# A hybrid diffusion backbone: the first modulation and the first input projection taken in two halves of the features

**Trace summary.** The page is one execution under the profiler, slowest core; times in us unless marked ns, Lnnn a source line. Parts: engine busy times, 40 slices in busy tenths (PEclk is TensorE's granted clock), DMA queues, the critical chain, the costliest instruction groups (busy, mean ns, idle before and its releaser), DMA issues.

```text
span 1696.8 us, 19511 instructions
## 1 busy us (share of the span) xinstructions
PE 1614.4 (95%) x7452; PEld 1270.2 (75%) x7452; DVE 1294.5 (76%) x1733; ACT 893.1 (53%) x1019; POOL 14.2 (1%) x30
## 2 busy tenths in 40 slices
PE   5999899899999999998989999999999999999996
PEld 2785657778888887785687778787887878788774
DVE  3844563797777765765668998898988889898897
ACT  3324173331222122444657776777777776777774
POOL 1000000000000000000000000000000000000000
PEclk8999999899999999999889999999999999999999
DMA  9225511354355643222148999899999999899982
GB/s 391 84 75 195 223 51 50 129 223 151 147 198 199 232 163 126 86 109 93 50 166 318 354 348 346 322 364 352 362 351 347 349 355 350 337 354 364 355 342 98
DMA packets 55971, 403.43 MB, mean 238 GB/s; under 512 B 6416, under 2 KB 6448, under 8 KB 8768
## 3 DMA queue, kind: packets, MB, share of 16 engines
q1 hardware_dynamic: 53712, 387.47, 60.0%
q0 software_dynamic: 2160, 14.63, 2.3%
HBM read 401.03 MB, written 1.05 MB: 237 GB/s over the span
## 4 chain that ended last, share of the span: by engine, by line
PE 74%; DVE 16%; ACT 5%; issue 3%; DMA 1%; SPq 0%; DVEq 0%; ACTq 0%
PE PS L443 20%; PE PS L445 19%; PE PS L444 19%; DVE w_lo L2275 6%; ACT w_hi L1493 3%; PE PS L751 2%; DVE arena L1634 1%; DVE w_lo L1621 1%; PE PS L1004 1%; PE PS L776 1%; PE PS L453 1%; DVE XT L1994 1%; PE PS L763 1%; PE PS L727 1%; DMA arena<-in_ada 1%
## 5 line engine op out<-in xcount | busy, mean ns | idle before, releaser
L2275 DVE TENSOR_TENSOR w_lo<-arena,w_hi 128x2048 fp32r<-128x2048 f32 x132 | 301.7, 2291 | 43.8 <-ACT w_hi L1493 43.8
L2275 DVE TENSOR_TENSOR w_lo<-raw,w_hi 128x2048 fp32r<-128x2048 f32 x129 | 295.1, 2291 | 32.7 <-ACT w_hi L1493 32.3
L1493 ACT CAST w_hi<-arena 128x2048 fp32r<-128x2048 f32 x132 | 251.6, 1910 | 46.9 <-PE PS L445 46.9
L1493 ACT CAST w_hi<-raw 128x2048 fp32r<-128x2048 f32 x129 | 246.9, 1917 | 44.2 <-PE PS L445 44.2
L443 PE MATMUL PS<-hT_hi,w_hi 128*128 128x512 f32 (+1 forms) x576 | 216.3, 376 | 8.4 <-DVE hT_lo L1767 7.0
L444 PE MATMUL PS<-hT_lo,w_hi 128*128 128x512 f32 (+1 forms) x576 | 213.8, 371 | 0.0
L445 PE MATMUL PS<-hT_hi,w_lo 128*128 128x512 f32 (+1 forms) x576 | 213.7, 371 | 0.0
L443 PE MATMUL PS<-w_hi,hT_hi 128*128 128x512 f32 (+1 forms) x448 | 178.5, 398 | 1.0 <-DVE w_lo L1621 0.6
L445 PE MATMUL PS<-w_hi,hT_lo 128*128 128x512 f32 (+1 forms) x448 | 174.6, 390 | 0.0
L444 PE MATMUL PS<-w_lo,hT_hi 128*128 128x512 f32 (+1 forms) x448 | 173.6, 387 | 0.0
L1621 DVE TENSOR_TENSOR w_lo<-raw,w_hi 128x2048 fp32r<-128x2048 f32 (+1 forms) x54 | 122.4, 2266 | 28.1 <-ACT w_hi L1123 28.0
(11 more groups left out here) (320 smaller groups left out, 2519.3 us busy)
## 6 DMA issues: line engine op xcount, KB each, us to landing
raw<-in_moe SPq DMA_DIRECT2D x132, 1024.0 KB, 5.4
arena<-in_moe SPq DMA_DIRECT2D x132, 1024.0 KB, 5.5
raw<-in_ffn SPq DMA_DIRECT2D x33, 1024.0 KB, 4.8
raw<-in_dot SPq DMA_DIRECT2D x28, 1024.0 KB, 4.8
raw<-in_ada SPq DMA_DIRECT2D x17, 1024.0 KB, 6.4
raw<-in_out SPq DMA_DIRECT2D x8, 1024.0 KB, 4.9
raw<-in_inb SPq DMA_DIRECT2D x8, 960.0 KB, 4.8
raw<-in_ina SPq DMA_DIRECT2D x5, 1024.0 KB, 5.1
```

Of the source, the lines that this page charges most:

```text
L1493: nc.scalar.copy(w_hi[:, x_slot(j), :], x_raw(n)).then_inc(x_hi, 1)
L2275: v.tensor_tensor(w_lo[:, x_slot(j), :], x_raw(NGR * (i % 2) + j), w_hi[:, x_slot(j), :].bitcast(F32), ALU.subtract).then_inc(x_lo, 1)
```

**Timings so far.**

- time, median of 3 runs (lowest to highest): 1696.27 us (1693.96 to 1698.13)
- the profiled execution's own time: 1698.63 us
- its span in the profile: 1696.8 us
- TensorE busy: 1614.4 us, 95% of the span
- VectorE busy: 1294.5 us, 76%
- ScalarE busy: 893.1 us, 53%
- weights and inputs read: 401 MB, mean 237 GB/s

**Reference program.**

```
mod = split(silu(c) @ w_ada + b_ada, 6)                 # 6 vectors of 1024
h   = rmsnorm(x, norm1_g) * (1 + mod[1]) + mod[0]       # every feature needs its scale and its shift
u   = h @ w_in                                          # 1024 -> 1696 columns: Hyena 768, pooling 256, latent attention 672
x   = x + mod[2] * (concat(hyena(u), pool(u), attention(u)) @ w_out)
x   = x + mod[5] * channel_mix(rmsnorm(x, norm2_g) * (1 + mod[4]) + mod[3])
```

**Modification.** The first stage of layer 0 is done in two halves of 512 features. TensorE makes groups 0 and 2 (shift and scale of features 0 to 511), and `norm` runs for k = 0 to 3. The projection goes over k for four column blocks (ct 0 to 3) at once. The w_ada groups 1 and 3 and their turns are placed inside it: half granules after k = 0, k = 1 and k = 2, the turn of group 1 after k = 2, the turn of group 3 inside k = 3, behind ct = 1. Then `norm` and the projection go on with k = 4 to 7, and ct = 4 and 5 follow one after the other. The stream's order is changed to match: w_ada 0, 1, 4, 5, then `ina` 0 and 1, then w_ada 2, 3, 6, 7, then `ina` 2. The first product of the filter network now stands after ct = 4 and the second after ct = 5; VectorE's and ScalarE's own lists keep them at ct = 2 and 4. The splits in `project_in` run one granule further ahead, and the `hyc` load waits for w_ada granule 7. Layer 1 keeps two column blocks in its loop over k; PSUM banks are given by number where the order needs it.

```diff
@@ -95,12 +95,12 @@
 
-    plan = [("ada", 0, i) for i in range(2 * BEFORE - 2)]
+    plan = [("ada", 0, i) for i in (0, 1, 4, 5)]
     for l in range(DEPTH):
-        plan.append(("ina", l, 0))
+        plan += [("ina", l, i) for i in range(2)]
         if l == 0:
-            plan += [("ada", 0, i) for i in range(2 * BEFORE - 2, 2 * BEFORE)]
-        plan += [("ina", l, i) for i in range(1, 3)]
+            plan += [("ada", 0, i) for i in (2, 3, 6, 7)]
+        plan.append(("ina", l, 2))
         plan += [("inb", l, i) for i in range(4)]
@@ -459,7 +459,7 @@
                     eng.wait_ge(act_done, after("cpad"))
-                    state["plain"] = bank(f"ada 0 {n}", {9: 6}.get(n))
+                    state["plain"] = bank(f"ada 0 {n}", {0: 0, 1: 6, 2: 1, 3: 1, 9: 6}.get(n))
                 group(0, n, half, state["plain"])
@@ -468,23 +468,21 @@
                 eng.wait_ge(act_done, after(f"row {l} {n}"))
-                o = bank(f"modT {l} {n}", 7 if n == 8 else None)
+                o = bank(f"modT {l} {n}", {0: 3, 1: 0, 2: 0, 3: 6, 8: 7}.get(n))
                 for j in range(4):
...
             def modulation():
-                for n in range(BEFORE):
-                    plain(n)
-                    if n == 1:
-                        eng.wait_ge(*loaded["start"])
-                        norm_sum(0, 1, (0, 1))
-                    if n == 2:
-                        norm_spread(0, 1, (0, 1))
-                    if n:
-                        turn(0, n - 1)
-                turn(0, BEFORE - 1)
+                plain(0)
+                eng.wait_ge(*loaded["start"])
+                norm_sum(0, 1, (0, 1))
+                plain_group(2, 0)
+                turn(0, 0)
+                plain_group(2, 1)
+                norm_spread(0, 1, (0, 1))
+                turn(0, 2)
 
@@ -532,7 +530,7 @@
                 eng.wait_ge(dve_done, after(f"ssum {l} {w}"))
-                o = bank(f"ss {l} {w}", (0 if l else 6) if w == 2 else 5 if l else None)
+                o = bank(f"ss {l} {w}", (0 if l else 6) if w == 2 else 5 if l else 2)
                 for t in tiles_of(streams):
@@ -540,7 +538,7 @@
 
-                o = bank(f"rs {l} {w}", 7 if w == 2 or l else None)
+                o = bank(f"rs {l} {w}", 7)
                 for t in tiles_of(streams):
@@ -549,35 +547,53 @@
                 sp = span(streams)
-                g = gindex[("ina", l, 0, 0)]
-                hi, lo = granule(g)
-                os = [bank(f"u {l} {ct}") for ct in range(2)]
+                first = 2 if l else 4
+                os, ws = [], []
                 for k in range(KD):
...
                         eng.wait_ge(dve_done, after(f"hT 0 1 {k} 0"))
-                    for ct in range(2):
-                        s = slice(256 * k + P * ct, 256 * k + P * ct + P)
-                        i = split3(os[ct][:, sp], hi[:, s], lo[:, s], hT_hi[:, k, sp], hT_lo[:, k, sp], k == 0, k == 7)
+                    for ct in range(first):
+                        g = gindex[("ina", l, ct // 2, 0)]
+                        if k == 0:
+                            ws.append(granule(g))
+                            os.append(bank(f"u {l} {ct}", ct if l else 2 + ct))
+                        s = slice(256 * k + P * (ct % 2), 256 * k + P * (ct % 2) + P)
+                        i = split3(os[ct][:, sp], ws[ct][0][:, s], ws[ct][1][:, s], hT_hi[:, k, sp], hT_lo[:, k, sp],
+                                   k == 0, k == 7)
                         if k == 7:
...
                             did(f"u {l} {ct}", f"used {g}")
-                for ct in range(2, 6):
+                        if l == 0 and k == 3 and ct == 1:
+                            turn(0, 3)
+                    if l == 0 and k == 0:
+                        plain_group(1, 0)
+                    if l == 0 and k == 1:
+                        plain_group(1, 1)
+                        plain_group(3, 0)
+                    if l == 0 and k == 2:
+                        plain_group(3, 1)
+                        turn(0, 1)
+                if l:
+                    state["next"] = 2
+                for ct in range(first, 6):
                     g = gindex[("ina", l, ct // 2, 0)]
                     hi, lo = granule(g)
-                    o = bank(f"u {l} {ct}")
+                    o = bank(f"u {l} {ct}", None if l else ct - 4)
                     for k in range(KD):
...
                     did(f"u {l} {ct}", f"used {g}")
-                    if l == 0 and ct in (2, 4):
-                        filters(0, 3 + (ct - 2) // 2)
+                    if l == 0:
+                        state["next"] = 2 + ct
+                        filters(0, ct - 1)
                 for b in range(2):
                     ts = own_tiles(l, b)
-                    os = {t: bank(f"B {l} {b} {t}", (6, 0, 1, 2, 3, 4)[2 * b + ts.index(t)] if l else None) for t in ts}
-                    if l:
-                        state["next"] = 5
+                    os = {t: bank(f"B {l} {b} {t}", (6, 0, 1, 2, 3, 4)[2 * b + ts.index(t)] if l else None if b else 2 + t)
+                          for t in ts}
+                    if l or b == 0:
+                        state["next"] = 5 if l else 6
                     for half in range(2):
@@ -1138,7 +1154,7 @@
                 if n:
-                    eng.wait_ge(pe_done, after(f"modT {l} {n - 1}"))
+                    eng.wait_ge(pe_done, after(f"modT {l} {({2: 0, 1: 2, 3: 1}).get(n, n - 1)}"))
                 nc.scalar.copy(rows[:, :], o).then_inc(act_done, 1)
@@ -1148,12 +1164,10 @@
                     square(0, 1, (0, 1), k)
-                for n in range(BEFORE):
-                    save_row(0, n)
-                    if n == 1:
-                        deviation(0, 1, (0, 1))
-                    if n == 2:
-                        upto(gindex[("ina", 0, 0, 0)])
+                save_row(0, 0)
+                deviation(0, 1, (0, 1))
+                save_row(0, 2)
+                upto(gindex[("ina", 0, 0, 0)])
 
@@ -1207,8 +1221,10 @@
 
-            def norm(l, w, streams):
-                for k in range(KD):
+            def norm(l, w, streams, ks=range(KD)):
+                for k in ks:
+                    if (l, w, k) == (0, 1, 1):
+                        upto(gindex[("ina", 0, 1, 0)])
                     for s in streams:
@@ -1220,7 +1236,7 @@
                 for ct in range(6):
-                    upto(ahead(gindex[("ina", l, 0, 0)], ct // 2 + 1 if ct < 5 else 4))
+                    upto(ahead(gindex[("ina", l, 0, 0)], (ct // 2 + 1 if ct < 5 else 4) if l else ct // 2 + 2))
                     eng.wait_ge(pe_done, after(f"u {l} {ct}"))
@@ -1561,7 +1577,11 @@
                     filters(1, 8)
-                norm(l, 1, streams)
+                if l == 0:
+                    norm(0, 1, streams, range(4))
+                    save_row(0, 1)
+                    save_row(0, 3)
+                norm(l, 1, streams, range(0 if l else 4, KD))
                 if l:
@@ -1654,21 +1674,20 @@
                 spread_inverse(0, 1, (0, 1))
-                for n in range(BEFORE):
-                    bias_mod(0, n)
-                    if n == 1:
-                        upto(gindex[("ina", 0, 0, 0)])
-                scales(0, 0)
-
-            def scales(l, w):
+                bias_mod(0, 0)
+                bias_mod(0, 2)
+                scales(0, 0, range(4))
+
+            def scales(l, w, ks=range(KD)):
 
...
                 for s in ((1,) if l and w else (0, 1)):
-                    v.scalar_tensor_tensor(out=gsc[:, l, w, :, s], in0=mod[:, l, 8 * j:8 * j + 8, s], scalar=1.0,
-                                           in1=par[:, l, g0:g0 + KD], op0=ALU.add, op1=ALU.mult).then_inc(dve_done, 1)
-                    did(f"gs {l} {w}")
+                    a, b = ks[0], ks[-1] + 1
+                    v.scalar_tensor_tensor(out=gsc[:, l, w, a:b, s], in0=mod[:, l, 8 * j + a:8 * j + b, s], scalar=1.0,
+                                           in1=par[:, l, g0 + a:g0 + b], op0=ALU.add, op1=ALU.mult).then_inc(dve_done, 1)
+                    did(f"gs {l} {w} {a}", f"gs {l} {w}")
 
@@ -1745,13 +1764,15 @@
 
-            def norm(l, w, streams):
+            def norm(l, w, streams, ks=range(KD)):
                 j = 3 * (w - 1)
                 rs = bank_of(f"rs {l} {w}")
-                eng.wait_ge(dve_done, after(f"gs {l} {w - 1}"))
-                for n in range(KD + 1):
+                eng.wait_ge(dve_done, after(f"gs {l} {w - 1} {ks[0]}"))
+                for n in range(ks[0], ks[-1] + 2):
                     k = n
-                    if k < KD:
+                    if (l, w) == (0, 1) and n in (1, 2):
+                        upto(gindex[("ina", 0, n - 1, 0)])
+                    if k <= ks[-1]:
                         for s in streams:
@@ -1759,7 +1780,7 @@
                     k = n - 1
-                    if k >= 0:
+                    if k >= ks[0]:
```

(9 more changed lines are left out.)

**Predicted.** TensorE, busy for 95% of the span, bounds the kernel, its start the DMA stream. Line 503, delayed 6.7 us by waits for the sines, carries that to the end: 1696.3 + 6.7 = 1703.0 us, range 1697.4 to 1707.0.

**Effect.** About level: a run takes 0.44% more time than it did.

The changed kernel takes 1705.62 us (median of 7 runs), the kernel before beside it 1698.10: ratio 1.0044, 95% interval 1.0034 to 1.0054, so 5.8 to 9.2 us slower. The profiled execution took 1703.95 us with a span of 1702.1; before it was 1698.63 and 1696.8, 5.3 less.

A forecast was written before the change was run, and what follows sets the result against it.

The forecast's parts named there:

- The earlier start: Layer 0's first projection: normalizing from groups 0 and 2 alone starts it at 33.2, 6.7 us earlier.
- What stands inside: TensorE, first projection to group 3's turn: matmuls, four half granules and two turns take 18.0 us, to 51.2.
- The seam: Between k = 3 and k = 4: TensorE waits 2.0 us for the normalization chain behind group 3's turn.
- The filter's products: Behind ct = 0: TensorE waits 3.2 and 2.3 us for two sines; line 503 starts 6.7 us later, at 93.9.
- To the end: From line 503 to the kernel's end: the 6.7 us lost are carried in full.
- No new stall behind it: Behind line 503: third granule's split ends some 12 us after the second sine, TensorE needs it 13.5 after.
- The rival of the clock at the seam: At the seam: idle drops TensorE's clock, 11 slow matmuls add 2.2 us; +8.9, 1705.2, chance 0.25.
- The sines in time: Filter's products: shorter lists from ct = 0 to the sines remove both waits; +1.2, 1697.4, chance 0.14.

The follow-up runs named there:

- the second measurement: The changed kernel measured again with no edit, beside the kernel before: 1705.37 us, ratio 1.0029 (1.0017 to 1.0041).
- group 1 ahead: Changed kernel with group 1's half granules before k = 0, its turn and group 3's work earlier: 1701.54 us, ratio 1.0014 to the kernel before.
- The run that takes both waits away, and the third one behind them: Changed kernel with both sines earlier, block 3's copy before the second sine, block 5's convolution after the third `inb` granule's split: 1698.88 us, ratio 0.9995.
- the split ahead: Changed kernel with the first `ina` granule's cast and split moved ahead of group 2's row and bias: 1701.48 us, ratio 1.0016 to the kernel before.
- the kernel before with its early product: Kernel before with the filter's second product after ct = 3 instead of ct = 4 on TensorE's list: 1705.92 us, ratio 1.0037.

**Why the prediction was right.**

It said 1703.0 in 1697.4 to 1707.0, slower with a chance of 0.68; measured were 1705.62 and a ratio that is slower by more than 0.3% (1.0034 to 1.0054; the second measurement's interval, 1.0017 to 1.0041, reaches below that). Of the 2.6 us between 1703.0 and 1705.62, 1.8 come from the kernel before, whose median of 1696.27 in three runs became 1698.10 in seven. Step by step, against the profiled execution:

- *The earlier start.* Forecast: turn's end 27.5, first matmul 33.2. Measured 27.3 and 32.55, and 34.59 in the second execution; the clock's fall near 20 us was taken from the earlier trace rows and came. Shown by rows, but that the turn's end agrees to 0.2 us is luck: the clock fell a step earlier than forecast (the half granule at 19.29 took 1.93, not 1.06) and rose again a step earlier (the turn at 26.32 took 0.95, not 1.85).
- *What stands inside.* Forecast 18.0 us up to the end of group 3's turn; 32.55 to 50.27 is 17.7.
- *The seam.* Forecast a wait of 2.0; it was 1.56, as the chain behind the turn took 3.1 and not 3.4.
- *The filter's products.* Forecast waits of 3.2 and 2.3, line 503's product 30.3 us after ct = 0, at 93.9. Measured 2.95 and 0.50, 30.1 after ct = 0 is copied, at 92.64. The second wait was mis-sized because the clock fell behind the first: eight matmuls at 0.40 instead of 0.22 and slower ones beside them, 1.6 us, which the second wait had room for. Where it did not fall (group 1 ahead) the second wait is 2.06. The place of line 501 doesn't depend on it, and the runs show that in four executions: 30.12 to 30.16 us after the copy.
- *To the end.* Forecast 6.7 us carried in full. In the profiled execution 5.3 to 5.5 are lost at line 501, at line 509 and at the end of the span; the ratios of the two measurements say 7.5 and 4.9. A wait put into the kernel before at the same place costs 6.3. Shown.
- *No new stall behind it*, with 12 us against 13.5: the slack was real and as thin as that. Once the waits for the sines were taken away, VectorE's split was late by 2.1 us.
- *The rival of the clock at the seam* did not happen; the clock fell 26 us later, behind line 496, at a place where the sines' list hides it. The rule of the Trainium skill's page TensorE: Matmul & The Clock Gate, section HAM oscillation — how this bites in real kernels, that long enough gaps between bursts send the array back to half clock, agrees with the trace in kind only: in the changed kernel the wait of 2.95 us was followed by eight slow matmuls and the seam's 1.56 by none, but with group 1 ahead a wait of 2.96 was followed by none and one of 2.06 by eight. The waits in that section's example are longer than the two us forecast at the seam, so the page spoke for this rival less than the prediction has it.
- *The sines in time* was the rival on the other side, priced at +1.2. The run that takes both waits away, and the third one behind them, ends at 0.9995 (0.9985 to 1.0004), from 2.5 us under to 0.7 us over the kernel before. The price lies just above that; what I had not priced is that the same edit needs two more lists put in order.

**What to carry to other kernels.**

A producer that now finishes four blocks at once, where it had finished two and then one at a time, starts every list that counts from its first block later; look for the consumer that waits for the end of such a list, here a small product that stands for nothing but a sine. Price a moved start by the list behind it, not by the engine that was won: 7.4 us earlier became 5.5 later. And when one wait is taken away, the next in-order list (a copy that frees a bank, a split behind a convolution) can stand a few us behind it, as it did here twice: reorder them together, with what is needed last put last.

**What was not expected.**

Single executions of the same code differ by several us, mostly through TensorE's clock. From line 509 to the end of the span it was 1597 us in the two first profiles, but 1592.8 with group 1 ahead (1696.0 - 103.25) and 1592.6 with the split ahead (1699.7 - 107.11), kernels that do the same there. TensorE's longest waits there agree to 0.7 us each, but its same 7093 instructions were busy for 1534.2 us in the two first profiles (granted clock 0.98) and for 1530.7 in the two others (0.99): 3.5 of the 4.3 us. The first projection of unchanged code started at 39.94 in one execution and at 42.82 in another (the kernel before with its early product, which differs only behind that point), chiefly because the last half granule and the two turns behind it ran at 1.2 GHz in the second (1.94 us, and 1.87 each) and at 2.4 GHz in the first (1.07 and 1.05). A step of 2 us, like the split ahead, can't be judged from one profile's span; its own rows, counted from the event that it hangs on, can.
